# First transfers of a hybrid decoder step: one DMA queue or two

**Trace summary.** One profiled execution on the slowest core, in us unless ns is written; L12 is line 12 of the kernel. 1 busy time (PEld: TensorE's weight loads), 2 busy tenths in 40 slices (PEclk: granted clock), 3 DMA queues, 4 the chain that ended last, 5 costly groups with the idle time before them and its releaser, 6 DMA issues.

```text
span 321.0 us, 5476 instructions; the slowest of 8 cores (316.2 to 321.0 us)
## 1 busy us (share of the span) xinstructions
PE 302.0 (94%) x2344; PEld 297.1 (93%) x2344; DVE 146.9 (46%) x267; ACT 127.3 (40%) x220; POOL 19.9 (6%) x44
## 2 busy tenths in 40 slices
PE   6899998599999999999999999999999999999990
PEld 5799988598999999999899989999999999999990
DVE  1678763997969976905632573000010000001115
ACT  3674896759695665512366133010000012000103
POOL 3102300000000000000000240000000000000202
PEclk9799999869999999999979999999999999999996
DMA  6997010100114896887337776877888887870001
GB/s 169 286 318 240 24 66 0 68 0 0 67 28 168 259 302 255 254 290 281 132 133 264 260 262 230 288 274 276 280 285 303 285 282 270 282 262 2 2 0 69
DMA packets 12679, 60.32 MB, mean 188 GB/s; under 512 B 1664, under 2 KB 3952, under 8 KB 7024
## 3 DMA queue, kind: packets, MB, share of 16 engines
q1 hardware_dynamic: 12656, 59.99, 55.8%
HBM read 59.15 MB, written 0.84 MB: 187 GB/s over the span
## 4 chain that ended last, share of the span: by engine, by line
PE 82%; DVE 8%; ACT 6%; DMA 2%; issue 1%; SPq 1%; ACTq 0%; DVEq 0%
PE ps L751 24%; PE ps L794 13%; PE ps L627 9%; PE ps L486 6%; PE ps L487 6%; PE ps L488 6%; PE ps L743 3%; DMA raw<-wt 2%; PE ps L563 2%; PE ps L564 1%; PE ps L565 1%; DVE cum L1182 1%; PE ps L480 1%; ACT L878 1%; PE ps L481 1%; PE ps L616 1%
## 5 line engine op out<-in xcount | busy, mean ns | idle before, releaser
L751 PE MATMUL ps<-x,slot 128*128 128x136 f32 x672 | 78.1, 279 | 0.4 <-ACT x L1040 0.4
L751 PEld LDWEIGHTS ps<-x,slot 128*128 128x128 f32 x672 | 77.9, 190 | 0.6 <-ACT x L1040 0.6
L486 PE MATMUL ps<-xh,hi 128*128 128x344 f32 x144 | 47.8, 332 | 3.4 <-DVE lo L1090 3.4
L487 PE MATMUL ps<-xl,hi 128*128 128x344 f32 x144 | 47.6, 330 | 0.0
L488 PE MATMUL ps<-xh,lo 128*128 128x344 f32 x144 | 47.5, 330 | 0.0
L794 PE MATMUL ps<-hid,slot 128*128 128x136 f32 x352 | 41.3, 279 | 0.0
L794 PEld LDWEIGHTS ps<-hid,slot 128*128 128x128 f32 x352 | 41.0, 190 | 0.0
L1386 DVE TENSOR_TENSOR hid<-sl,ps 128x136 f32<-128x136 f32 x21 | 6.2, 297 | 68.6 <-PE ps L751 68.2
L1052 ACT ACTIVATE sl<-ps 128x136 f32<-128x136 f32 x21 | 6.0, 284 | 67.4 <-PE ps L751 67.4
L486 PEld LDWEIGHTS ps<-xh,hi 128*128 128x128 f32 x144 | 28.4, 197 | 3.7 <-issue 3.7
L627 PE MATMUL ps<-x_own,slot 128*128 128x136 f32 x224 | 28.9, 291 | 0.0
(11 more groups left out here) (237 smaller groups left out, 417.9 us busy)
## 6 DMA issues: line engine op xcount, KB each, us to landing
slot<-stream SPq DMA_DIRECT2D x44, 1024.0 KB, 6.3
raw<-xn SPq DMA_DIRECT2D x7, 512.0 KB, 5.1
x_raw<-xt SPq DMA_DIRECT2D x8, 344.0 KB, 8.6
raw<-wt SPq DMA_DIRECT2D x5, 512.0 KB, 3.8
x_raw<-xt SPq DMA_DIRECT2D x8, 172.0 KB, 5.5
x_own<-xo SPq DMA_DIRECT2D x1, 544.0 KB, 14.6
y_out<-res SPq DMA_DIRECT2D x4, 136.0 KB, 1.8
mask<-mask_in SPq DMA_DIRECT2D x1, 518.0 KB, 14.0
```

The source lines that it names most:

```text
L486: pe.matmul(out, hi[b][:, c, :], xh[k][:, c, :], start=(c == 0), stop=False)
L487: pe.matmul(out, hi[b][:, c, :], xl[k][:, c, :], start=False, stop=False)
L751: return pe.matmul(ps[2 * m + f % 2][:, 0:W], weight(B_GU + (2 * f + m) * KC + c), x1[:, c, :], start=(c == 0), stop=(c == KC - 1))
```

**Old kernel.**

| what | us |
|---|---|
| times of 3 runs | 346.57, 323.76, 345.94 |
| the profiled execution's own time | 323.1 |
| its span, slowest core (core 2) | 321.0 |
| spans of the 8 cores | 316.2 to 321.0 |
| TensorE matmul busy | 302.0 (94%) |
| VectorE busy | 146.9 (46%) |
| ScalarE busy | 127.3 (40%) |

**Reference program.**

```python
proj = u @ w_in                               # (T, 1024) @ (1024, 2576)
q, k, v, g_gla, z_lr, x_rg, g_rg = jnp.split(proj, IN_SPLITS, axis=-1)
log_a = jax.nn.log_sigmoid(z_lr @ gla_w_gate + gla_b_gate) / GATE_TAU
o, s_new = gla_chunked(q, k, v, log_a, s_gla)
xc, buf_new = causal_conv(x_rg, conv_buf, rg_conv_w, rg_conv_b)
hs, h_new = rg_lru(xc, h_rg, rg_w_a, rg_b_a, rg_w_x, rg_b_x, rg_lambda)
y = jnp.concatenate([y_gla, hs * gelu(g_rg)], axis=-1) @ w_out
x = layer_norm(DN_ALPHA * x + y, ln1_g, ln1_b)
x = layer_norm(DN_ALPHA * x + swiglu(x, w_gate, w_up, w_down), ln2_g, ln2_b)
```

**Change tried.** SyncE's queue begins with the eight parts of the first chunk of x. The z weights and the two pieces of the first weight tile are issued by ScalarE, ahead of its first wait.

```diff
@@ block.sync
-            sp.dma_start(z_raw[:, :, :], zw_in).then_inc(z_loaded, 16)
-
-            sp.dma_start(raw[0][:, HEAD, :], wt[0][:, HEAD, :]).then_inc(head_loaded, 16)
-            x_part(0)
-            x_part(1)
-            sp.dma_start(raw[0][:, REST, :], wt[0][:, REST, :]).then_inc(tile_loaded[0], 16)
-            for i in range(2, X_CUTS[0]):
+            for i in range(X_CUTS[0]):
                 x_part(i)
@@ block.scalar
+            act.dma_start(z_raw[:, :, :], zw_in).then_inc(z_loaded, 16)
+            act.dma_start(raw[0][:, HEAD, :], wt[0][:, HEAD, :]).then_inc(head_loaded, 16)
+            act.dma_start(raw[0][:, REST, :], wt[0][:, REST, :]).then_inc(tile_loaded[0], 16)
             act.wait_ge(z_loaded, 16)
```

**Predicted.** TensorE, busy 94% of the span, was taken to bound the kernel. From 323.5 us, 0.3 us was subtracted for the third step moving from 10.50 to 10.2 us, giving 323.2 us, range 321.4 to 325.4 us.

**Outcome.** The kernel needs nearly the same time, 0.29% more.

The changed kernel is slightly slower: over 12 executions of the kernel before and 14 of the changed one, the medians are 323.7 and 324.4 us, and the ratio is 1.0029 (95% interval 1.0016 to 1.0042), some 0.9 us. Executions in which the cores of a die ran at a lowered clock throughout are left out of every comparison here. The profiled execution took 324.45 us, with a span of 322.4 us on its slowest core, core 4 (before: 323.1 us and 321.0 us on core 2).

A forecast was written before the change was run, and what follows sets the result against it.

The forecast's parts named there:

- where it acts: Start of TensorE's unbroken work: transfers matter only until its third step over the contraction, at 10.50 us, held by the rest.
- carried to the end nearly whole: From 10.50 us on TensorE runs with no gap, so a shift of that moment should reach the end nearly whole.
- the earlier x and the later weights nearly cancel: At TensorE's third step: x issued 0.9 us earlier against later weights; 10.50 us becomes 10.2 us, about 1 us doubt.
- the slower case: x crowds out the weight tile, landing 2 us later; slow-clock stretch twice, some 1.5 us more: about 327 us.
- the first products may start up to 0.9 us earlier: At TensorE's first step: x issued at about 0.81 instead of 1.71 us lets products start up to 0.9 us earlier.
- the table load: ScalarE's 1.28 us load; if ahead of its issues, z weights leave at about 2.1 us, the rest at about 3.0 us.
- the clock: TensorE's stretch at a granted clock of 0.58, 3.90 us for 15 matmuls, might come twice, costing some 1.5 us more.

**Why the prediction missed by a small step.**

The prediction was 323.2 us, 0.3 us below its 323.5 us for the kernel before, with a range of 321.4 to 325.4 us. The measured median, 324.4 us, lies in the range, but on the other side: the ratio is 1.0029 (1.0016 to 1.0042), slower beyond its interval. Almost all the weight (0.95) was on a change within 2%, and that held.

- **Right: where it acts.** It said that only the start of TensorE's unbroken work matters, the third step of the first products, held by the rest of the first weight tile. After the change the same chain stands there. The step's median start over the cores went from 10.52 to 11.59 us (+1.07 us), and the kernel became 0.9 us slower.
- **Too simple: "carried to the end nearly whole".** That 1.07 and 0.9 us lie so close is in part luck, as some of the 0.9 us is the clock's (below). Where matmuls put into the wait for the rest kept the clock up from the third step on, that step came 1.7 us later than in the kernel before (medians), and the mean span of a core grew by 0.9 us. TensorE does wait again later: before the change, it idled 4.1 us between 60 and 120 us on core 2.
- **Wrong, the step that failed: "the earlier x and the later weights nearly cancel", with the third step at 10.2 us.** Sharing the DMA engines with x was named but priced at next to nothing in the sum; only the slower case had it, at 2 us. It is the normal case: the rest took 7.35 us from issue to landing (median) instead of 5.45 us. Issued 0.92 us sooner, it landed 1.0 us later. Nor could an earlier x have cancelled a later rest: the chain that held the third step ran over the landing of the rest, ScalarE's copy and VectorE's subtraction of it; of x it held only the subtraction that VectorE does next, and not the landing.
- **Wrong: "the first products may start up to 0.9 us earlier".** They started 0.56 us later (7.42 instead of 6.86 us). x did land earlier (its first part at some 3.7 instead of 5.7 us), but ScalarE converts in a fixed order, head before x, and the head took 4.65 us instead of 2.50 us from the same issue time. The early x had nothing to gain, and the head, issued at the same time as before, landed 2.15 us later with it in flight from the other queue.
- **Wrong in its detail, without effect: the table load.** It was supposed, with an "if", to stay ahead of ScalarE's issues, so that the z weights would leave at about 2.1 us. It went behind them: they left at 0.81 us, and the 1.28 us load ended at 3.49 us, before they had landed.
- **Half right: the clock.** It was put into the slower case only. Of the profiled cores, 3 of 8 ran 8 or more matmuls at the slow clock before, 7 of 8 after; from the third step on, 2 of 8 ran five or more before and 6 of 8 after.

The main cause of the measured loss is that the rest of the first weight tile left the queue in which the six later parts of x stood behind it. Three runs show it. With that one transfer put back on SyncE's queue, ahead of those parts and issued at the same time, it landed in 5.90 us instead of 7.35 us (7.05 us when the changed kernel ran again, on the same chip as these three), and the kernel took 0.9967 (0.9947 to 0.9987) of the time of before, though the z weights and head stayed on ScalarE's queue and were converted 1.4 to 1.8 us later than before. With the rest alone moved to ScalarE's queue the kernel took 1.0038 (1.0020 to 1.0057). And with the rest on ScalarE's queue but the later parts of x held back, it landed in 5.35 us, so the queue itself is not slow. This agrees with the Trainium skill, "DMA: Bandwidth & Descriptors", section "Issuing engines are not separate DMA queues": transfers issued from different engines end up on the same 16 DMA engines and interleave there.

How the 0.9 us splits between the later start and the clock is less sure. On the chip on which the changed kernel ran again, the mean span of a core is 318.6 us before (28 executions) and 319.3 us changed (10), and the mean granted clock 0.979 and 0.977 (a difference of 0.0023). Across the cores of the kernel before, the span falls by 2.4 us for 0.01 of clock, so by this estimate the clock stands for some 0.6 us of those 0.7 us. The first 14 executions of the changed kernel had 319.8 us and 0.976; the kernel before has no such records from the same occasion. That is a relation between records, not a test.

Filling the wait with 8 matmuls was to be the test. No core then had a slow matmul from the third step on, and the mean clock was that of the kernel before on the same chip (0.9785 against 0.9790), but the filler itself delayed the third step, to 12.21 us. The kernel took 1.0013 (0.9988 to 1.0038) of the time of before, and the mean span of a core was 319.5 us against 318.6 us: with the clock nearly equal, a third step 1.7 us later still cost something. The split stays open.

Both parts hang on the queue of that one transfer, as putting the rest back removed both (one core of eight with the slow stretch). But the late landing of the rest is not behind every fall of the clock. On four of the seven cores it came in the first two steps, after a wait of 1.9 to 2.9 us for the first step (before the change, on one core, after 2.0 us); with the rest put back the head landed a little sooner too (4.30 instead of 4.65 us) and the first step started at 7.08 instead of 7.42 us.

**What to carry to other kernels.**

Here a second DMA queue brought no bandwidth in the stretch that counted: the DMA engines were busy 0.96 of the time at 267 GB/s between the first and third step before, and 0.95 at 257 GB/s after (the slowest core of each). What it took away was an order. So keep a large transfer that gates the start in one queue with the less urgent ones behind it, and see whether smaller ones can go elsewhere to let it out sooner. With the z weights and the head alone on ScalarE's queue this kernel was 0.3% faster: both landed later than before (3.15 and 4.30 us after issue instead of 1.80 and 2.50 us), but the rest was issued at 1.72 instead of 2.65 us and converted 0.5 us earlier. The rest moved with them turned that into a loss of 0.3%. When a transfer moves to a queue of its own, price it anew by all that is in flight beside it, and ask which of the things waited for together lands last, since an early one gains nothing.

**What was not expected of the hardware.**

- A transfer of 64 KB, issued at the same 0.81 us, took 1.80 us with only its own queue's transfers behind it and 3.15 us (medians) with x issued at the same moment from the other queue: here a small first transfer suffered as well.
- The place of ScalarE's table load went with what stood ahead of its first activation. It began at 0.81 us in the kernel before, with a wait ahead of that activation, at 1.73 us behind two issues, at 2.21 us behind three, and at 3.02 us or later where a wait and one issue stood there. It took 1.28 us on every core of every profile; the Trainium skill, "ScalarE: Activation LUTs", section "What ACT_TABLE_LOAD costs", has about 1283 ns for the load, and the trace agrees.
- After 3.09 us without work between two steps, TensorE ran at a granted clock of 0.50; another core of the same execution, after 2.33 us, stayed at 1.00. The levels are those of the Trainium skill, "TensorE: Matmul & The Clock Gate", section "What's actually happening", 1.2 and 2.4 GHz. The length of one wait doesn't settle it, though. In the kernel before, core 2 had idled only 1.55 us of the 3.60 us ahead of its third step, and its clock fell to a mean of 0.58 in the next 3.90 us. With the rest alone moved, core 0 waited 3.22 us and its clock stayed at 1.00 (busy time by stretch; the second number behind the stretch is TensorE's busy time, and the last three are the granted clock, the DMA share and GB/s):

```profile
8.51:11.73 3.22, 0.00 (x0) 0.03 (x1) 1.53 (x3) 2.11 (x5) 0.00 (x0) 1.00 0.89 259
11.73:16.00 4.27, 4.26 (x27) 4.27 (x28) 2.89 (x6) 2.97 (x5) 0.89 (x7) 1.00 1.00 304
```

- Eight matmuls put into the wait for the rest took 1.95 us on a core at full clock and 3.45 us on one that had fallen.
